# One more pair over the prompt's tokens alone, two more sample shares, and token sums moved ahead of the mixed pair

## What was changed

The mixed pair goes over the prompt alone, and the shares are eight instead of six, in four sums instead of three; the shares' banks, loads and counts follow. The prompt's token sums are made after the last pair of the pooled columns, in another order, and wait for the kept h to come back after that pair's P5. A mixing product waits for its own group. The additions of P7, P4 and P5 stand between the steps of VectorE's last pooling. The last sample tile's two halves are interleaved, with the ranks turned after two of its sixteen products and flipped after four.

```diff
-        SHARES = tuple(range(2, KD))
-        SHARE_AFTER = (8, 24, 48)
+        SHARES = tuple(range(KD))
+        SHARE_AFTER = (8, 24, 48, 80)
+        share_bank = lambda f: f if f < 6 else f - 4
...
-            pr.prompt = pr.branch == 1 and not pr.mixed
+            pr.prompt = pr.branch == 1
...
-                if pr.mixed:
+                if pr is B_PAIRS[1]:
                     sp.wait_ge(block_done, made(pr, "P5"))
                     sp.dma_start(h_kept, h_kept_rows).then_inc(h_kept_moved, 16)
...
-                        summed(pr, name)
+                        if not (pr.mixed and name in ("P7", "P4", "P5")):
+                            summed(pr, name)
...
-                        pooling(3)
+                        pooling(3, lambda one: summed(pr, one))
...
-                    if pr.mixed and name == "P3":
-                        dve.wait_ge(block_done, made(pr, "P5"))
-                        dve.wait_ge(h_kept_moved, 48)
-                        token_sum(5, n3, n22, n12)
-                        token_sum(6, n12, n12, n11)
-                        token_sum(7, n2, n22, n12)
-                        token_sum(8, n4, n21, n2)
...
                 own.did(dve.tensor_tensor(sum_a[:, 1:n], z[:, 0:n - 1], z[:, 1:n], ALU.add))
                 src, dst, a = sum_a, sum_b, 1
+                if added:
+                    added("P7")
                 while 2 * a < w:
...
                     src, dst, a = dst, src, 2 * a
+                    if added and a < 8:
+                        added("P4" if a == 2 else "P5")
...
                 weight_sums(nxt, 1)
+                if pr is B_PAIRS[1]:
+                    dve.wait_ge(block_done, made(pr, "P5"))
+                    dve.wait_ge(h_kept_moved, 48)
+                    token_sum(5, n12, n12, n11)
+                    token_sum(6, n2, n22, n12)
+                    token_sum(7, n3, n2, n11)
+                    token_sum(8, n4, n21, n2)
...
                         if pr.prompt:
-                            pe.wait_ge(token_sums_ready, 7)
+                            pe.wait_ge(token_sums_ready, 6)
                         block_product(pr.block[name], s2, s_2)
                     elif name == "P7":
+                        if pr.prompt:
+                            pe.wait_ge(token_sums_ready, 7)
...
-                        if name == MIX[0]:
+                        q = MIX.index(name)
+                        if not q:
                             pe.wait_ge(branch_constants_in, 32)
-                            pe.wait_ge(pooled_by_pool, 4)
-                            pe.wait_ge(pooled_by_dve, 8)
-                        q = MIX.index(name)
+                        if q % 4 == 0:
+                            pe.wait_ge(pooled_by_pool, q // 2 + 2)
+                        elif q % 4 == 2:
+                            pe.wait_ge(pooled_by_dve, q + 2)
...
-            pe.wait_ge(merge_added, MERGED_ADDS + 2)
-            rows_out(PROMPT_PAIRS, 0, at={(0, 5): lambda: pe.wait_ge(merge_added, MERGED_ADDS + 3)})
-            rows_out(PROMPT_PAIRS, 1, at={(1, 4): turn_ranks, (1, 5): flip_ranks})
+            pe.wait_ge(merge_added, MERGED_ADDS + 3)
+            rows_out(PROMPT_PAIRS, 0, at={(0, 5): lambda: pe.wait_ge(merge_added, MERGED_ADDS + 4)})
+            rows_out(PROMPT_PAIRS, 1, at={(1, 0): turn_ranks, (1, 1): flip_ranks}, both_halves=True)
```

More of the change, by code:

```diff
@@ L419, in build @@
             pr.block = {name: next_block(3 if pr.kind == "u" else 4) for name in pr.order}
-            pr.block = {name: (m, (prompt_bank if pr.prompt else bank_pair)[bank], free) for name, (m, bank, free) in pr.block.items()}
+            pr.block = {name: (m, (prompt_bank if pr.prompt and name not in MIX else bank_pair)[bank], free) for name, (m, bank, free) in pr.block.items()}
             g0 += 4 if pr.gate or pr.kind == "u" else 0
@@ L609, in late_share @@
                 f = SHARES[s]
-                sp.wait_ge(block_done, BLOCKS + f - 1)
+                sp.wait_ge(block_done, BLOCKS + f + 1)
                 load_share_p(f + 2, pair_weights_in[s])
@@ L639, in load_share_gate @@
                 col = COL_G + D + P * f
-                sp.dma_start(share_gate_w[(f - 2) % 4], w_in[:, col:col + P].rearrange("(k p) n -> p k n", p=P)).then_inc(landed, 16)
+                sp.dma_start(share_gate_w[f % 4], w_in[:, col:col + P].rearrange("(k p) n -> p k n", p=P)).then_inc(landed, 16)
             def load_share_p(f, landed):
@@ L655, in _ @@
             rows_turn(PROMPT_PAIRS - 1, False, late_share)
-            for f in SHARES[2:4]:
-                sp.wait_ge(block_done, BLOCKS + f - 1)
+            for f in SHARES[2:6]:
+                sp.wait_ge(block_done, BLOCKS + f + 1)
                 load_share_p(f + 2, pair_weights_in[f % 2])
+                if f < 4:
+                    load_share_gate(f + 4, p_tiles_in)
             sp.wait_ge(merged_tile_taken, TILES - 1)
@@ L1146, in _ @@
             for f in SHARES:
[L1147 to L1150, removed]
+                act.wait_ge(block_done, BLOCKS + f + 1)
+                if f >= 2:
+                    act.wait_ge(merge_added, MERGED_ADDS + f // 2)
+                act.activation(share_gate[:, f % 2, :], PS[:, share_bank(f), 0:T_SAMPLE], ACT.Sigmoid).then_inc(gate_ready, 1)
             act.wait_ge(h2_ready, PT)
@@ L1544, in gate_pair, with pooling @@
                     y_block_sums(pr.branch)
-            def pooling(g):
+            def pooling(g, added=None):
                 w = WINDOWS[g]
@@ L1793, in share_sum @@
             def share_sum(j):
-                f, bank = 2 * j + 2, 2 * j
+                f, bank = 2 * j, share_bank(2 * j)
                 dve.wait_ge(gate_ready, GATES + 2 * j + 2)
@@ L2184, in p_product @@
                 pe.wait_ge(p_tiles_in, pr.p_in)
-                block_product(pr.block[name], p_tile[f], y_of[pr.branch][:, :, HT * t:HT * t + HT])
+                n = NT if pr.prompt else HT
+                block_product(pr.block[name], p_tile[f], y_of[pr.branch][:, :, n * t:n * t + n])
             def spatial(t):
@@ L2267, in _, with rows_out @@
             pe.wait_ge(mod2_rows_copied, 1)
-            def rows_out(i, s, between=None, at={}):
+            def rows_out(i, s, between=None, at={}, both_halves=False):
                 t = 2 * i + s
@@ L2276, in rows_out @@
                     pe.wait_ge(y_gated, t - 1)
[L2277 to L2283, removed]
+                for n in range(2 * KD):
+                    h, k = (n % 2, n // 2) if both_halves else (n // KD, n % KD)
+                    last = pe.matmul(y_ps[s][:, 512 * h:512 * h + 512], m_tile[s][:, k, :], (wo_first[:, k, :] if k + 1 < KD else wo_last)[:, 512 * h:512 * h + 512],
+                                     start=k == 0, stop=k == KD - 1)
+                    if (h, k) in at:
+                        at[h, k]()
+                    if n == KD - 1 and between:
                         between()
@@ L2337, in share @@
             def share(f, at={}):
-                bank = f - 2
+                bank = share_bank(f)
                 if f == SHARES[0]:
                     pe.wait_ge(p_tiles_in, late.p_in + 16 * 8)
-                elif f >= 6:
-                    pe.wait_ge(p_tiles_in, late.p_in + 16 * (f + 3))
-                if bank < 4:
+                elif f >= 4:
+                    pe.wait_ge(p_tiles_in, late.p_in + 16 * (f + 5))
+                if f >= 6:
+                    pe.wait_ge(merge_added, MERGED_ADDS + 2)
+                elif bank < 4:
                     pe.wait_ge(y_gated, PT - 1 if bank < 2 else PT)
@@ L2348, in share @@
                 for k in range(KD):
-                    pe.matmul(PS[:, bank, 0:T_SAMPLE], share_gate_w[bank % 4][:, k, :], h_sample[k // KH][:, k % KH, :], start=k == 0, stop=k == KD - 1)
+                    pe.matmul(PS[:, bank, 0:T_SAMPLE], share_gate_w[f % 4][:, k, :], h_sample[k // KH][:, k % KH, :], start=k == 0, stop=k == KD - 1)
                     if k in at:
                         at[k]()
-                if f >= 4:
-                    pe.wait_ge(pair_weights_in[f % 2], 32 * ((N_PAIRS + 1 - f % 2) // 2) + (16 if f < 6 else 32))
+                if f >= 2:
+                    pe.wait_ge(pair_weights_in[f % 2], 32 * ((N_PAIRS + 1 - f % 2) // 2) + 16 * (f // 2))
                 for k in range(KB):
@@ L2356, in share @@
                 last.then_inc(block_done, 1)
-            share(2)
+            share(0)
             logits_part(0, PT - 2)
-            share(3, {2: lambda: logits(PT - 2), 7: lambda: turn_aff(1, PT - 3)})
-            share(4, {1: lambda: turn_h(1, PT - 1), 2: lambda: turn_aff(0, PT - 2), 5: lambda: logits_part(1, PT - 1),
+            share(1, {2: lambda: logits(PT - 2), 7: lambda: turn_aff(1, PT - 3)})
+            share(2, {1: lambda: turn_h(1, PT - 1), 2: lambda: turn_aff(0, PT - 2), 5: lambda: logits_part(1, PT - 1),
                       7: lambda: logits(PT - 1)})
```

## The program it belongs to

```python
h = _ln(x) * (1 + sc1) + sh1
z = jnp.dot(h, w_in[l])
yb = _multiscale_pool(z[..., OFF_B:OFF_C], b_wg[l], b_scale[l])
gates = jax.nn.sigmoid(z[..., OFF_G:]).reshape(B, T, N_BRANCHES, D_MODEL)
merged = (gates[:, :, 0] * jnp.dot(ya, p_a[l]) + gates[:, :, 1] * jnp.dot(yb, p_b[l])
          + gates[:, :, 2] * jnp.dot(yc, p_c[l]) + gates[:, :, 3] * jnp.dot(yd, p_d[l]))
y = jnp.dot(merged, w_o[l])
x = _ln(ALPHA * x + g1 * y, ln1_g[l], ln1_b[l])
h = _ln(x) * (1 + sc2) + sh2
y = _expert_choice(h, r_w[l], r_b[l], e_w1[l], e_w3[l], e_w2[l])
```

## Baseline

| what | value |
|---|---|
| time, median of 3 (lowest to highest) | 2582.87 us (2581.14 to 2583.02) |
| profiled execution, its span | 2580.9 us, 2579.1 us |
| TensorE, VectorE, ScalarE, GpSimd busy | 98%, 40%, 18%, 15% of the span |
| the chain that ended last | PE 92%, ACT 2%, POOL 2%, DVE 1%, DMA 1% |
| mean granted TensorE clock | 0.993 of full speed |

### Its profile

The page is one execution under the profiler, slowest core; times in us unless marked ns, Lnnn a source line. Parts: engine busy times, 40 slices in busy tenths (PEclk is TensorE's granted clock), DMA queues, the critical chain, the costliest instruction groups (busy, mean ns, idle before and its releaser), DMA issues.

```text
span 2579.1 us, 33176 instructions
## 1 busy us (share of the span) xinstructions
PE 2518.2 (98%) x13428; PEld 1782.3 (69%) x13428; DVE 1032.5 (40%) x1895; ACT 455.6 (18%) x848; POOL 378.6 (15%) x478
## 2 busy tenths in 40 slices
PE   7999999999999999999999999989999999999997
PEld 3555666677777777777775444667888878888785
DVE  2566777422354544455456467851000000000005
ACT  2334776200111100011102112120000000000003
POOL 2334443000000000000050012021111111111113
PEclk9999999999999999999999999999999999999999
DMA  7004112210111101101011072449777787777875
GB/s 273 25 16 122 39 50 85 64 33 25 33 42 32 41 17 42 49 25 41 25 41 53 17 278 90 163 178 347 270 246 259 240 278 267 248 258 240 278 268 204
DMA packets 228991, 342.08 MB, mean 133 GB/s; under 512 B 7312, under 2 KB 108976, under 8 KB 228896
## 3 DMA queue, kind: packets, MB, share of 16 engines
q1 hardware_dynamic: 220704, 318.27, 36.1%
q0 software_dynamic: 8192, 22.49, 3.4%
HBM read 312.66 MB, written 28.08 MB: 132 GB/s over the span
## 4 chain that ended last, share of the span: by engine, by line
PE 92%; ACT 2%; POOL 2%; DVE 1%; DMA 1%; issue 1%; SPq 1%; DVEq 0%; POOLq 0%; ACTq 0%
PE PS L2180 35%; PE PS L2403 21%; PE PS L2421 9%; PE PS L2084 6%; PE PS L2279 5%; PE PS L2175 4%; PE PS L2410 2%; POOL RT L740 2%; PE PS L2126 2%; ACT RT L971 2%; PE PS L2053 1%; DMA R<-in_w_in_dram 1%; PE PS L2349 1%; PE PS L2136 1%; PE PS L2385 1%
## 5 line engine op out<-in xcount | busy, mean ns | idle before, releaser
L2403 PE MATMUL PS<-RQ,R 128*128 128x160 f32 (+1 forms) x3072 | 423.9, 298 | 0.0
L2403 PEld LDWEIGHTS PS<-RQ,R 128*128 128x128 f32 x3072 | 416.6, 190 | 0.4 <-issue 0.4
L2180 PE MATMUL PS<-R,RW 128*128 128x320 f32 x928 | 255.9, 432 | 0.0
L2180 PE MATMUL PS<-RQ,RT 128*128 128x320 f32 x912 | 250.2, 432 | 0.0
L1828 DVE TENSOR_TENSOR RQ<-RQ,PS 128x160 f32<-128x160 f32 (+1 forms) x128 | 40.8, 319 | 481.3 <-ACT RQ L1160 481.3
L2180 PEld LDWEIGHTS PS<-R,RW 128*128 128x128 f32 x928 | 175.9, 190 | 72.8 <-issue 0.2
L2421 PE MATMUL PS<-R,RQ 128*128 128x512 f32 x512 | 224.4, 596 | 0.5 <-DVE RQ L1828 0.5
L2180 PEld LDWEIGHTS PS<-RQ,RT 128*128 128x128 f32 x912 | 172.9, 190 | 71.6 <-issue 0.2
L724 POOL TENSOR_TENSOR carried<-half 128x1 f32<-128x1 f32 x154 | 52.1, 338 | 893.3 <-DVE RQ L1834 492.3
L2421 PEld LDWEIGHTS PS<-R,RQ 128*128 128x128 f32 x512 | 95.8, 190 | 121.0 <-issue 121.0
L2084 PE MATMUL PS<-R,RW 128*128 128x512 f32 (+1 forms) x480 | 176.4, 525 | 2.3 <-DMA R<-in_w_in_dram 2.3
(11 more groups left out here) (358 smaller groups left out, 3021.0 us busy)
## 6 DMA issues: line engine op xcount, KB each, us to landing
R<-in_e_w_dram SPq DMA_DIRECT2D x80, 2048.0 KB, 10.8
RV<-in_e_w_dram SPq DMA_DIRECT2D x16, 2048.0 KB, 7.9
RW<-in_w_in_dram SPq DMA_DIRECT2D x39, 512.0 KB, 4.1
R<-in_w_ada_dram SPq DMA_DIRECT2D x16, 1024.0 KB, 5.1
RT<-in_p_all_dram SPq DMA_DIRECT2D x30, 256.0 KB, 3.2
RT<-in_w_in_dram SPq DMA_DIRECT2D x13, 512.0 KB, 5.3
RY<-in_x_dram SPq DMA_DIRECT2D x10, 512.0 KB, 3.8
y_rows<-RW SPq DMA_DIRECT2D x10, 512.0 KB, 2.8
```

The source lines that it names most:

```text
L2180: last = pe.matmul(dst[:, h, :], a[:, k, :], b[:, k, HN * h:HN * h + HN], start=k == 0, stop=k == depth - 1)
L2403: last = pe.matmul(ab_ps[j % 2][:, m, 0:n], w_half[c][:, k, (j % 4) * P:(j % 4 + 1) * P], xgT[:, k, 0:n], start=k == 0, stop=k == KD - 1)
```

## A guess before measuring

TensorE, busy 98% of the span, was taken to bound the kernel before and after. The tail's 5.5 us loss minus the mixed pair's 4 us gain gave +1.5 us: 2584.4 us, range 2577.5 to 2589.5.

## On the chip

About level: a run takes 0.13% more time than it did.

The changed kernel takes 2587.19 us (median of 22 runs, 2585.86 to 2588.32), the kernel before 2584.27 us in the same 22 rounds (2581.14 to 2586.61). The ratio is 1.0013, 95% interval 1.0007 to 1.0019: slower by 1.8 to 4.9 us. The profiled execution took 2586.33 us, its span is 2584.5 us.

The account below looks back on a forecast made before the run.

Parts of the forecast that it names:

- The saving on the products: Mixed pair on TensorE: seven products and four uses of p, 1024 columns instead of 1280, save about 9.5 us.
- The stretching of the token sums: Mixed pair: four token sums beside GpSimd's pooling end some 14 us after they start; P6 waits up to 2 us.
- The wait of the fourth mixing product: Mixed pair: it needs P3's bank, and P3 is added only after pooling and three weight sums; 2 to 5 us.
- The two shares: Tail: 10.4 us more TensorE work, about 5 us fitting its wait for gathered rows; first expert about 5.5 us later.
- Interleaving the last tile: Tail: twelve of the last sample tile's sixteen products follow the ranks, before the gathered rows' turning; no separate size.
- The strongest way named to the other side: Faster, chance 0.13: token sums and pooling unstretched, mixed pair keeps 8 us, gather wait leaves 2 us of shares; 2577 us.

## Afterwards

### Why the prediction came out right in its sum, and wrong in its terms

The prediction said +1.5 us (2584.4 us, counted from the 2582.87 us of the first three runs; range 2577.5 to 2589.5, no difference beyond 0.2% the likeliest); measured were 2587.19 us and a ratio of 1.0013, that is +3.4 us. The main cause of the loss is that the mixed pair (branch b's first gate pair with the eight mixing products and the uses of p behind it) gave back all that its shorter products saved, because VectorE's addition of P3, the last of the pair's seven products, came too late. Before, it began 1.3 us after TensorE was done with P3; in the changed kernel 9.0 us after that, behind VectorE's own pooling and weight sums, and so 3.9 us later after the pair's first product although the products were shorter. TensorE waited for the bank that it frees, and worked at half clock behind that wait. With this addition moved from behind the pooling's ends and three weight sums to right after the pooling's last sum, the kernel took 2579.97 us, 7.2 us less than as changed and faster than the kernel before (ratio 0.9985, interval 0.9975 to 0.9994).

- **The saving on the products: right.** Eleven products (the seven, and four uses of p) of 0.85 us less each, about 9.5 us, were forecast. The four uses of p alone fell from 17.3 to 13.8 us. The seven products fell from 30.1 to 26.3 us; the stretched token sums, which three of the seven (P6, P7, P4) waited for, took the other 2.2 us (with GpSimd held back until the sums were made, the seven took 24.0 us).
- **The stretching of the token sums: right.** They were to take 14 us beside GpSimd's pooling, with up to 2 us of waiting; they took 14.3 us, against 2.28 us for one alone. VectorE's sums, with two SBUF inputs, and GpSimd's pooling sums took 4.34 and 4.29 us beside each other, against 2.28 and 2.37 us alone, about what taking turns would give. The Trainium skill, page "SBUF — State Buffer", section "SBUF: two separate sides", says that such operations hold a port pair that GpSimd shares, one at a time and for the whole instruction; the rows agree. But with GpSimd held back until the sums were made, the kernel took 2587.75 us: VectorE's own pooling then met GpSimd's instead.
- **The wait of the fourth mixing product: right in its cause, too small in its price.** It needs P3's bank, and "2 to 5 us" of waiting was forecast. The wait was 6.33 us, and the prediction had no term for the clock: in that wait it fell from 1.00 to 0.50, and the five mixing products behind it, with ScalarE's copies of them, took 9.6 us, against 7.6 us with the addition moved forward, where the clock stayed at 1.00. It had no term for ScalarE's copies either: those of all eight mixing products stand behind P3's addition in ScalarE's program and take 7.0 us in a row. So the stage, forecast to give back about 4 us, lost 2.2 us (57.3 to 59.4 us): a term wrong by 6 us. In one other execution of the same stage the clock was back about 3 us earlier and the stage took 57.8 us, a loss of only 0.6 us; in the others it was 59.3 to 59.4 us.
- **The two shares: right as far as the rows' turning, too dear beyond it.** Two shares cost 10.4 us of TensorE's time, 5 us of which were to go into its wait for the first expert's gathered rows: "the first expert starts about 5.5 us later" was forecast; from the sort's start, the gathered rows were turned 5.5 us later (49.6 to 55.1 us). The step that failed is that all of this was taken to reach the end. Before, TensorE idled 6.2 us for these rows, its clock fell to 0.50, and the first expert began at half speed. In the changed kernel it idles 1.1 us there and the clock stays at 1.00, so that the way from the rows' turning to the second expert is 2.5 us shorter (68.2 to 65.7 us; 3.5 us against a second profile of before). Net, the tail lost 2.1 to 3.0 us. With the two shares all but left out and the old tail order, it lost 0.7 to 1.7 us in one run.
- **Interleaving the last tile** was counted only as a delay of twelve products. It is also what makes the tail bearable, for it lets the ranks be turned, and the gather begin, early. With the halves one after the other and the ranks turned after 13 products, one run took 2595.46 us.

The two misses, about 6 us too good in the mixed pair and about 3 us too bad in the tail, partly cancelled; that the sum came out so near is in part luck. The strongest way named to the other side, token sums without stretching, did not occur. The stages of the profiled executions differ by 4.3 to 5.2 us in all, the timed medians by 2.9 us; the interval of the ratio reaches from 1.8 to 4.9 us. With the mixed pair at 57.8 us instead of 59.4 the stages would differ by 2.7 to 3.6 us, but how often it takes which was not measured.

### What to carry to other kernels

When a product that feeds a ring of banks waits, look up which addition frees the bank and where that addition stands in its engine's program: moving one addition of 0.68 us ahead of work that was needed later was worth 7 us here. When products get shorter, ask whether the next stage still waits for them, or for an engine whose own work has not become shorter. Price a wait of TensorE with the clock behind it, not by its length alone: making this wait 4.8 us shorter gave the stage 6.9 us back, the rest being the clock; and the shares that filled the wait in the tail got part of their price back. Sharing a pooling out between VectorE and GpSimd did not split the time here while both summed from SBUF; holding one back only moved the place where they met.

### What the runs showed that was not expected

The idle stretch with its half clock moved from one place of the kernel to another. The kernel before has it ahead of the first expert (6.2 us idle, clock 0.50 up to about 1695 us) and none in the mixed pair; the changed kernel has it in the mixed pair (6.3 us idle, clock 0.50 up to about 1372 us) and none ahead of the first expert. How soon the clock comes back differs between executions of the same work: in the mixed pair the five products behind the wait took 9.6 us in one execution and 8.0 in another, and in two executions of the kernel before the clock ahead of the first expert was at 0.71 and at 0.50 in the same two microseconds, and the second expert started 117.8 and 118.7 us after the sort's start.
